# A fused two-block kernel: part of the third mixer's output projection is placed inside the last steps of its attention

## The edit

The weight stream is reordered and so is TensorE's program. For output tiles 0 to 3 the 12 matmuls on the linear attention's rows are made apart from those on the chosen attention's: tile 0 at the start of step 8, tile 1 at the start of step 9, tile 2 at the start of step 10, tile 3 between the loop and the last head's weighted sum. Then come the first three row tiles of the chosen attention for output tiles 0 to 2 (27 matmuls), and only behind them the wait for the last pair of heads. The banks are chosen so that four output tiles can stand open. The linear attention's rounded rows get tiles of their own, so that they can be made in steps 4 to 7 rather than 8 to 10; the tanh tile shrinks to two slots, and GpSimd's later clearing of tiles waits for the end of the projection.

```diff
+    for m in range(4):
+        ab_out(m, (4, 5, 6, 7))
+    for m in range(3):
+        ab_out(m, (0, 1, 2))
+    for m in range(3):
+        ab_out(m, (3,))
+    ab_out(3, (0, 1, 2, 3))
+    for m in range(4, KD):
+        ab_out(m, (4, 5, 6, 7, 0, 1, 2, 3))
...
-                self.b_tanh = sb("b_tanh", [P, 8, TT], att)
+                self.b_tanh = (self.b_work[:, 0:TT], sb("b_tanh", [P, TT], att)[:, :])
+                self.b_y_high = sb("b_y_high", [P, GLA_H, TT], att, F32R)
+                self.b_y_low = sb("b_y_low", [P, GLA_H, TT], att, F32R)
...
+AB_OUT_BANKS = (3, 5, 0, 1, 2, 4, 0, 1)
...
@@ ScalarE, after exp(i) and copy_turned(i - 3) of each step
-            if i == 8:
+            if 4 <= i < 8:
+                round_head(i - 4)
+            if i == 9:
                 act.wait_ge(*sig.product("b_ga", 3))
-                round_head(0)
-                round_head(1)
-            if i == 9:
-                round_head(2)
-                round_head(3)
                 round_heads(0)
...
@@ VectorE, at the end of a step, behind the gate's silu
-            if i == 9:
-                low_head(0)
+            if i in (5, 7):
+                low_head(i - 5)
             if i == 10:
-                low_head(2)
                 low_pair(0)
...
@@ TensorE
+        def out_rows(m, ks, xs, before=None):
+
+            for k in ks:
+                if before is not None:
+                    before(k)
+                ins = multiply(bank(AB_OUT_BANKS[m])[:, 0:TT], w.take(), xs[k], xs is gla and k == 0, xs is not gla and k == 3)
+                w.finished(ins, *(("out", 2, m) if xs is not gla and k == 3 else ()))
+
+        def gla_ready(k):
+            pe.wait_ge(*((s.y_low_pool, k // 2 + 1) if k % 2 else (s.y_low, 16 + k // 2 + 1)))
...
+            if i >= DSA_H:
+                if i == DSA_H + 2:
+                    pe.wait_ge(s.d_biased, DSA_H)
+                out_rows(i - DSA_H, range(4), gla, gla_ready if i == DSA_H else None)
...
+        chosen = operand(range(4), T2)
+        out_rows(3, range(4), gla)
+        weigh(DSA_H - 1)
+        for m in range(3):
+            out_rows(m, range(3), chosen, (lambda k: pe.wait_ge(s.y_low, 16 + 2 + k + 1)) if m == 0 else None)
+        pe.wait_ge(s.y_low, 16 + 2 + 4)
+        for m in range(3):
+            out_rows(m, (3,), chosen)
+        out_rows(3, range(4), chosen)
+        for m in range(4, KD):
             if m >= 6:
-                pe.wait_ge(s.sum_added, m - 5)
+                pe.wait_ge(s.sum_added, m - 3)
+            out_rows(m, range(4), gla)
+            out_rows(m, range(4), chosen)
...
@@ GpSimd
-    pool.wait_ge(s.y_low, 16 + 6)
+    pool.wait_ge(*sig.product("out", 2, KD - 1))
     for place in (t.e_dqz, t.r_qz):
         pool.memset(place[:], 0.0).then_inc(s.cd_zeroed, 1)
```

More of the change, by code:

```diff
@@ L210, in weight_plan, with ab_out @@
     feature_major(("b_ga",), "w_in_ab_2", 0, spans(1536, 4), n_rows=D)
-    feature_major(("out", 2), "w_out_ab_2", 0, spans(0, 8), rows=list(range(512, D)) + list(range(512)))
+    def ab_out(m, rows):
+        for k in rows:
+            plan.tile("w_out_ab_2", 0, range(P * k, P * k + P), spans(0, 8)[m])
+        if rows[-1] == 3:
+            plan.ends("out", 2, m)
+    for m in range(4):
[7 more added lines that the diff above has]
+        ab_out(m, (4, 5, 6, 7, 0, 1, 2, 3))
     feature_major(("r_first",), "w_in_cd_2", 0, spans(0, 2) + spans(1536, 4), n_rows=D, together=True)
@@ L1090, in round_head @@
             act.wait_ge(s.heads_gated, h + 1)
-            act.copy(t.h_high[:, 4 + h, T2], t.mT[:, 4 + h, T2]).then_inc(s.y_rounded, 1)
+            act.copy(t.b_y_high[:, h, T2], t.mT[:, 4 + h, T2]).then_inc(s.y_rounded, 1)
         def round_heads(p):
@@ L1100, in mixer_ab @@
                 act.wait_ge(*sig.emptied(name, m))
-                act.activation(t.b_tanh[:, n, :], src[:, m, :], ACT.Tanh, scale=0.5).then_inc(s.silu_tanh, 1)
+                act.activation(t.b_tanh[n % 2], src[:, m, :], ACT.Tanh, scale=0.5).then_inc(s.silu_tanh, 1)
             if i < DSA_H:
@@ L1970, in low_head @@
         def low_head(h):
-            y_low(16 + h + 1, 4 + h, T2, t.mT[:, 4 + h, T2])
+            dve.wait_ge(s.y_rounded, 16 + h + 1)
+            dve.tensor_tensor(t.b_y_low[:, h, T2], t.mT[:, 4 + h, T2], t.b_y_high[:, h, T2].bitcast(F32), ALU.subtract).then_inc(s.y_low, 1)
         def low_pair(p):
@@ L1992, in mixer_ab @@
                 name, gate, m = gates[n]
-                silu(n + 1, gate[:, m, :], t.b_tanh[:, n, :])
+                silu(n + 1, gate[:, m, :], t.b_tanh[n % 2])
             if 0 <= i - 2 < 4:
                 gate_head(i - 2)
-            if i == 9:
-                low_head(0)
+            if i in (5, 7):
+                low_head(i - 5)
             if i == 10:
-                low_head(2)
                 low_pair(0)
@@ L2013, in mixer_cd @@
             dve.wait_ge(*sig.product("out", 2, m))
-            add_out(t.xT[:, m, :], bank(m % 6)[:, 0:TT])
+            add_out(t.xT[:, m, :], bank(AB_OUT_BANKS[m])[:, 0:TT])
             if m in (3, 5):
@@ L2839, in weigh @@
             matmul(b[half, META + P:TT], t.b_va[:, 2, vc], t.d_t12[:, h % 2, 2 * P:3 * P], False, True).then_inc(s.d_weighed, 1)
+        gla = [(t.b_y_high[:, h, T2], t.b_y_low[:, h, T2]) for h in range(GLA_H)]
+        def out_rows(m, ks, xs, before=None):
[6 more added lines that the diff above has]
+            pe.wait_ge(*((s.y_low_pool, k // 2 + 1) if k % 2 else (s.y_low, 16 + k // 2 + 1)))
         for i in range(DSA_H + 3):
@@ L2842, in mixer_ab @@
                 unit(*gates[GATE_AT.index(i)])
+            if i == DSA_H:
+                wait_emptied("b_gb", 4)
+                wait_emptied("b_ga", 4)
+            if i >= DSA_H:
+                if i == DSA_H + 2:
+                    pe.wait_ge(s.d_biased, DSA_H)
+                out_rows(i - DSA_H, range(4), gla, gla_ready if i == DSA_H else None)
             if i == 0:
@@ L2854, in mixer_ab @@
                 turned_heads(i - 3)
[L2855 to L2864, removed]
+        chosen = operand(range(4), T2)
[8 more added lines that the diff above has]
+        for m in range(4, KD):
             if m >= 6:
-                pe.wait_ge(s.sum_added, m - 5)
-            product(bank(m % 6)[:, 0:TT], operand((4, 5, 6, 7, 0, 1, 2, 3), T2), ("out", 2, m), last_head if m == 0 else None)
+                pe.wait_ge(s.sum_added, m - 3)
+            out_rows(m, range(4), gla)
+            out_rows(m, range(4), chosen)
     def mixer_cd():
@@ L3033, in gated_low @@
             pool.wait_ge(s.y_rounded, n + h + 1)
-            pool.tensor_tensor(t.h_low[:, k0 + h, toks], t.mT[:, k0 + h, toks], t.h_high[:, k0 + h, toks].bitcast(F32),
+            pool.tensor_tensor(t.b_y_low[:, h, toks], t.mT[:, k0 + h, toks], t.b_y_high[:, h, toks].bitcast(F32),
                                ALU.subtract).then_inc(s.y_low_pool, 1)
```

## The computation

```python
oa = dsa_attention(hd(aq, A_HEADS), hd(ak, A_HEADS), hd(av, A_HEADS),
                   hd(iq, IDX_HEADS), ik, iw, rel_bias, chunk, valid, topk)
oa = oa.reshape(bsz, P, -1) * jax.nn.silu(ag)
log_a = jax.nn.log_sigmoid((ba @ gate_w2 + gate_b).astype(jnp.float32)) / GLA_TAU
...
ob = gla_chunked(f(bq, B_HEADS), f(bk, B_HEADS), f(bv, B_HEADS), hd(log_a, B_HEADS))
ob = head_rms(ob).reshape(bsz, P, -1).astype(h.dtype) * jax.nn.silu(bg)
return jnp.concatenate([oa, ob], axis=-1) @ w_out
```

## The kernel as it stood

| what | value |
|---|---|
| median of 3 runs | 1147.04 us (1147.03 to 1150.06) |
| the profiled execution | 1149.08 us |
| its span | 1147.7 us |
| TensorE busy over the span | 1084.7 us (95%) |
| VectorE, ScalarE busy | 717.6 us (63%), 533.6 us (46%) |
| share of TensorE in the chain that ended last | 82% |
| last transpose of step 7 (head 4) starts | 917.26 us, takes 0.27 us |
| last transpose of step 8 (head 5) | 922.61 us, 0.42 us |
| last transpose of step 10 (head 7) | 932.58 us, 0.42 us |
| low part of the last pair of heads (VectorE) | 937.50 us, 0.44 us |

### Profiler output for the unedited kernel

The page is one execution under the profiler, slowest core; times in us unless marked ns, Lnnn a source line. Parts: engine busy times, 40 slices in busy tenths (PEclk is TensorE's granted clock), DMA queues, the critical chain, the costliest instruction groups (busy, mean ns, idle before and its releaser), DMA issues.

```text
span 1147.7 us, 18955 instructions
## 1 busy us (share of the span) xinstructions
PE 1084.7 (95%) x7878; PEld 1005.4 (88%) x7878; DVE 717.6 (63%) x1330; ACT 533.6 (46%) x918; POOL 20.3 (2%) x28
## 2 busy tenths in 40 slices
PE   8999989999999889999999999899999989998986
PEld 8988889999999788878999999899878769797986
DVE  4799666555565948875765555677736646645553
ACT  5545445454443426553554444444325535235552
POOL 0000000000002000000000000000000010000000
PEclk8999999999999889999999999899989979999989
DMA  8443335555552420114465555333332314332201
GB/s 323 166 166 128 111 110 194 180 192 207 184 184 74 150 108 37 38 37 137 170 212 184 184 184 184 110 132 127 113 106 99 111 37 166 128 110 74 74 37 37
DMA packets 23220, 152.27 MB, mean 133 GB/s; under 512 B 2552, under 2 KB 4744, under 8 KB 5600
## 3 DMA queue, kind: packets, MB, share of 16 engines
q1 hardware_dynamic: 21488, 146.01, 35.8%
q10 hardware_dynamic: 1248, 3.35, 0.8%
q0 software_dynamic: 400, 1.72, 0.4%
HBM read 150.00 MB, written 1.07 MB: 132 GB/s over the span
## 4 chain that ended last, share of the span: by engine, by line
PE 82%; DVE 9%; ACT 6%; issue 2%; DMA 1%; ACTq 0%
PE psum L2239 72%; DVE weights_low L1267 2%; ACT weights_high L735 2%; PE psum L2402 2%; PE psum L2401 1%; PE psum L2558 1%; PE psum L2412 1%; PE psum L2704 1%; PE psum L2706 1%; DMA residual<-x_t_dram 1%; PE psum L2732 0%; DVE c_k L1367 0%; ACT d_prob L1078 0%; PE psum L2593 0%; DVE c_blocks L1634 0%
## 5 line engine op out<-in xcount | busy, mean ns | idle before, releaser
L1267 DVE TENSOR_TENSOR weights_low<-weight_ring,weights_high 128x1024 fp32r<-128x1024 f32 x273 | 331.2, 1225 | 209.4 <-ACT weights_high L735 208.3
L735 ACT CAST weights_high<-weight_ring 128x1024 fp32r<-128x1024 f32 x273 | 282.6, 1046 | 243.7 <-PE psum L2239 219.4
L2239 PE MATMUL psum<-operand_high,weights_high 128*128 128x256 f32 (+1 forms) x1240 | 374.3, 302 | 22.3 <-DVE operand_low L1314 9.7
L2239 PE MATMUL psum<-operand_high,weights_low 128*128 128x256 f32 (+1 forms) x1240 | 358.3, 289 | 0.0
L2239 PE MATMUL psum<-operand_low,weights_high 128*128 128x256 f32 (+1 forms) x1240 | 358.0, 289 | 0.0
L2239 PEld LDWEIGHTS psum<-operand_high,weights_high 128*128 128x128 f32 x1240 | 242.6, 196 | 27.5 <-issue 13.1
L2239 PEld LDWEIGHTS psum<-operand_low,weights_high 128*128 128x128 f32 x1240 | 242.0, 195 | 2.1
L2239 PEld LDWEIGHTS psum<-operand_high,weights_low 128*128 128x128 f32 x1240 | 241.9, 195 | 0.0
L2239 PE MATMUL psum<-hidden_high,weights_high 128*128 128x256 f32 x512 | 144.1, 281 | 0.0
L2239 PE MATMUL psum<-hidden_low,weights_high 128*128 128x256 f32 x512 | 143.2, 280 | 0.0
L2239 PE MATMUL psum<-hidden_high,weights_low 128*128 128x256 f32 x512 | 143.1, 280 | 0.0
(11 more groups left out here) (369 smaller groups left out, 1561.5 us busy)
## 6 DMA issues: line engine op xcount, KB each, us to landing
weight_ring<-weights_dram SPq DMA_DIRECT2D x136, 1024.0 KB, 4.9
constants<-constants_dram ACTq DMA_DIRECT2D x1, 2152.0 KB, 8.1
d_bias<-by_distance_dram POOLq DMA_DIRECT2D x1, 1664.0 KB, 7.7
weight_ring<-weights_dram SPq DMA_DIRECT2D x2, 512.0 KB, 6.5
out_t<-squares SPq DMA_DIRECT2D x2, 512.0 KB, 3.0
constants<-constants_dram SPq DMA_DIRECT2D x1, 945.0 KB, 8.5
residual<-x_t_dram ACTq DMA_DIRECT2D x3, 256.0 KB, 7.6
params<-params_dram ACTq DMA_DIRECT2D x1, 315.0 KB, 7.9
```

Source lines behind the costliest of these rows:

```text
L735: nc.scalar.copy(t.w_high[:, n % SPLITS, :], raw).then_inc(s.weights_rounded, 1)
L1267: nc.vector.tensor_tensor(t.w_low[:, n % SPLITS, :], raw, t.w_high[:, n % SPLITS, :].bitcast(F32), ALU.subtract).then_inc(s.weights_split, 1)
L2239: return pe.matmul(out, lhs, rhs, start=start, stop=stop, skip_group_check=True)
```

## Timing with the edit

New time over old: 0.9968, so close to no change.

| | before | after |
|---|---|---|
| median, 13 runs each | 1147.66 us (1144.06 to 1150.06) | 1145.36 us (1140.76 to 1146.06) |
| ratio after to before | | 0.9968, 95% interval 0.9956 to 0.9980 |
| the profiled execution | 1149.08 us | 1141.26 us |
| its span | 1147.7 us | 1139.9 us |

The ratio makes the kernel 3.7 us faster (2.3 to 5.0 us); the two medians lie 2.3 us apart, the two means 3.4 us. The two profiled executions lie 7.8 us apart, more than that: the one of after is among the fastest of its kernel. So the spans are not compared; a stretch is, "the stretch" from here on: from the start of the last transpose of step 7 to the first matmul of the fourth mixer. It took 43.70 us before (917.26 to 960.96) and takes 40.63 us now (914.04 to 954.67), 3.07 us less. Of the other 4.7 us between the two profiles, 3.22 us lie ahead of the stretch and 1.51 us behind it.

The account below looks back on a forecast made before the run. Steps 3 to 7 were taken as TensorE-bound; after them 9.1 of 42.3 us were idle or slow clock. Less 2.6 and 2.4 us, the gain was 4.1 us, up to 6.5; 4.6 was chosen: 1142.4 us, range 1139.6 to 1144.8.

Parts of the forecast that it names:

- 54 x 0.128 = 6.9 us leave the stream: Projection behind the last wait: 54 matmuls at 0.128 us each move ahead of it, taking 6.9 us out of the stream.
- About 2.6 us idle once the first six matmuls are made: Step 8: TensorE idles about 2.6 us, since linear rows 2 and 3 are ready only near 921.0.
- The clock falls again, for about 5 us of work without a gap; half speed costs 2.4 us: TensorE from 921: never idle, its clock rises after some 5 us; half speed until then costs 2.4 us.
- the one rise that it saw: TensorE's clock in the kernel before: it rose at 934 after work without a gap from 928.9.
- Its sum of 4.1 us: From 917.5 to 959.8: 9.1 us idle or slow clock, less 2.6 us idle and 2.4 us half speed, gains 4.1 us.
- I lean a little above the lower case: Whole gain: 4.6 us chosen, between 4.1 us (lower case) and 6.5 us if the clock holds.
- Rounding the linear heads there should cost nothing: Attention steps 3 to 7, TensorE-bound: a few added copies on ScalarE (10.68 us busy) and VectorE (14.78 us) cost nothing.
- The strongest way to the other side: Steps 8 to 10 at half clock take 6.8 us each instead of 5.0 us; kernel about 1150.5 us; slower given 0.04.
- What follows starts earlier by as much: Behind the projection: everything later starts earlier by the gain, 4.1 us up to 6.5 us.

## Looking back

### Why the prediction was right, and where its steps missed

**The outcome.** The forecast was 1142.4 us from 1147.04 us, a gain of 4.6 us, with a range of 1139.6 to 1144.8 us. The kernel became faster by 3.7 us (2.3 to 5.0 us); from 1147.04 us that is 1143.4 us, inside the range. The direction and the mechanism were right; the size was too large. Faster by over 0.3% had been given 0.76, and 0.32% (0.20% to 0.44%) lies on that border. In the stretch from the last transpose of step 7 to the first matmul of the fourth mixer the gain was 3.07 us, 43.70 to 40.63 us, by one profile of each kernel.

**The main cause.** The change puts projection matmuls into steps in which TensorE waited and ran at half clock. With them kept out of the steps, and all else of the change in place, the same stretch took 44.41 us: no gain, or about 0.4 us if its longer half clock (an estimated 1.1 us) is taken off. What it gains is mostly the clock. With the waits filled by matmuls of ones, whose result nobody uses, so that the clock stays at its upper level, the kernel before takes 38.63 us and the changed one 37.59 us. Moving work into waits thus gives 1.04 us; the loss to half clock sinks from 5.07 us (43.70 - 38.63) to 3.04 us (40.63 - 37.59), which gives the other 2.03 us. The fillers held up neither kernel measurably: what TensorE waited for still came last, or within 0.05 us of them.

**How far this holds for the whole kernel.** The whole times alone do not show this cause. With the projection kept out of the steps the kernel was still 2.5 us faster than before (ratio 0.9978, 0.9962 to 0.9993), and that interval overlaps the one of the change (0.9956 to 0.9980). The granted clock of every run says more. It averaged 0.9616 over 29 runs of the kernel before, 0.9648 over the 13 of the change and 0.9635 over 12 with the projection kept out. Among the 29, time falls by about 0.9 us for each 0.001 of clock (correlation -0.96). By that estimate the clock is worth 3.0 of the change's 3.7 us, which agrees with the stretch (half clock for about 6.8 us instead of 13.7 us, which by itself raises the mean of the whole by 0.0030), and 1.8 of the other kernel's 2.5 us. In that kernel's stretch the clock was lower than before (0.81 beside 0.84), so it gained it elsewhere; why stays open.

**"54 x 0.128 = 6.9 us leave the stream; what they cost in the steps decides."** Right, and the cost was more than half. The waits that were there before in steps 8 to 10 and ahead of the last pair of heads were 2.21, 0.83, 0.93 and about 0.3 us, 4.3 us in all. The change has a single wait instead, but of 3.25 us.

**"About 2.6 us idle once the first six matmuls are made."** Mis-sized: 3.25 us. The cause was placed right, low parts that come late, but not all of it. The prediction let GpSimd make its low part beside VectorE's silu. The silu then took 1.00 us instead of 0.43 us, and the low part that TensorE waited for came behind it: 0.57 of the 0.65 us that were missing. With the linear heads rounded one to two steps earlier the stretch took 34.83 us, 5.80 us less than the change: 3.04 us of that is the clock, as the filled wait shows alone, and the other 2.76 us, by subtraction, the wait.

**"The clock falls again, for about 5 us of work without a gap; half speed costs 2.4 us."** The fall was right and the time short: half clock from about 919.0 to 925.6, 6.6 us, with a loss of 3.04 us by the filled wait. The prediction took the duration from the one rise that it saw. Together the two steps were 1.3 us too hopeful (0.65 and 0.64 us). Its sum of 4.1 us less these is 2.8 us, near the 3.07 us measured. "I lean a little above the lower case" went the wrong way.

**"Rounding the linear heads there should cost nothing."** Right for TensorE's order of work, wrong for VectorE's: the collision above is its price, and it fell on the chain.

**"The strongest way to the other side: the clock stays at half through steps 8 to 10."** It did not. The clock rose during step 9's projection matmuls, and TensorE had no wait between 918.32 and the end of the projection. The 1150.5 us given for this case does not follow from its own terms either: with the last wait over near 945, the 117 matmuls left take 15.0 us and end near 960.0, 0.2 us later than the 959.8 us before, so about 1147 us.

**"What follows starts earlier by as much."** Not settled. The chain behind the projection kept its shape, with a first wait of 1.29 us instead of 1.15 us, but the time from there to the end differs from profile to profile by up to 5 us (181.7 to 186.7 us).

The Trainium skill, "TensorE: Matmul & The Clock Gate", section "Part 1: The HAM clock gate (the "warmup" mystery)", says that "the default state is throttled, and activity releases the throttle". The traces agree: the clock fell behind a stretch with 1.03 us busy of 4.26 us, and it did not fall when that wait held matmuls of ones.

### What to carry to other kernels

Work that is moved into an idle stretch must be ready when the stretch begins. Here the operands were made in the very step ahead of it, and making them one to two steps earlier took a further 5.80 us from the stretch, nearly twice what the whole change had given. Ask of every wait of TensorE what the clock does behind it: the wait of 3.25 us cost another 3.04 us, and a few useless matmuls of the right number are a quick test of how much is clock and how much is wait. Size such fillers by a measured duration, since 26 of them where 14 were enough gave back 2.29 of the 3.04 us.

### What the runs showed of the hardware

- GpSimd slows VectorE in some pairs of instructions. A VectorE scalar_tensor_tensor with two operands in memory (128x272) took 1.00 us beside GpSimd's tensor_tensor and 0.43 us without it. It moved with GpSimd when the rounding moved one step ahead (1.01 us beside step 7, 0.43 us beside step 8). In the kernel before, the low part of the first pair had taken 0.78 us beside GpSimd's subtraction, where 0.44 us is usual. A weight split (1.23 us) beside GpSimd's memset kept its 1.23 us. The Trainium skill, "SBUF — State Buffer", section "Who interferes with whom", says that a VectorE instruction with two SBUF inputs contends with a GpSimd instruction that reads SBUF and not with one that only writes it; these numbers agree with both halves.
- A matmul of 128 fp32 columns of ones leaves two records and takes 0.223 us at full clock (5.80 us for 26), twice what the spacing of 0.11 us between records had suggested.
- The granted clock elsewhere is not the same in each profile, and that limits how well a whole-kernel ratio can be explained. In 5 us around step 4 of the attention it was 0.66 in five profiles (the change, the heads rounded earlier, no projection in the steps, the change with 14 fillers, the kernel before with 9, 4 and 4 fillers) and 1.00 in the three others (the kernel before, the same with 18, 8 and 8 fillers, the change with 26). In the 15 us that begin 85 us after the first matmul of the fourth mixer (1045.96 to 1060.96 in the kernel before) it was 0.87 before and 1.00 with no projection in the steps. Behind its stretch that kernel took 181.83 us where it was 186.74 us, which is how its profile ends earlier though the stretch was 0.71 us longer. Likewise the change with its wait filled by 14 was 9.6 us faster than before, with 6.11 us in the stretch. Whether the change shifts these later clock falls, or they fall by chance, stays open: no run isolates it.
